# Normalising both head groups in one pass, and the gate's bias row through a matmul

## The edit

`dve_norm` works once a block on both groups (a 4-dimensional view of banks 4 and 5) instead of once a group, and the semaphore `mixa_ok` counts blocks. In `pe_gemv` the bias row comes as one more matmul into the same PSUM bank, float32, one row of ones times the row; `dve_mod` then does the multiply alone, from PSUM. The row is loaded to one partition and not to 128. All tables of order are new; of them the lines of the changed steps are shown.

```diff
 PE_AT = {
...
-    "mixt": (range(0, 8), [31, 43, 69, 81, 99, 117, 127, 137]),
-    "mod": (range(4, 12), [4, 24, 42, 50, 83, 111, 116, 126]),
...
+    "mixt": (range(0, 8), [30, 43, 66, 84, 99, 110, 128, 137]),
+    "mod": (range(4, 12), [4, 26, 48, 54, 79, 111, 116, 126]),
-    "pv": (range(0, 64), [9, 11, 12, 13, 14, 15, 16, 23, 28, 32, 33, 34, 37, 38, 39, 40, 44, 46, 48, 51, 53, 55, 56, 57, 61, 63, 68, 70, 71, 73, 75, 76, 79, 82, 84, 86, 89, 93, 94, 96, 98, 100, 101, 102, 105, 106, 107, 108, 114, 118, 119, 121, 122, 123, 124, 125, 128, 129, 130, 131, 132, 133, 134, 135]),
...
+    "pv": (range(0, 64), [7, 9, 10, 11, 13, 15, 16, 20, 27, 29, 31, 34, 36, 38, 40, 41, 44, 45, 46, 47, 51, 55, 57, 59, 62, 63, 65, 69, 70, 72, 77, 78, 81, 83, 87, 88, 89, 92, 93, 94, 98, 100, 104, 105, 106, 107, 108, 109, 115, 117, 120, 121, 122, 123, 124, 125, 127, 129, 130, 131, 132, 133, 134, 135]),
...
 ACT_AT = {
...
 DVE_AT = {
...
-    "dmod": (range(4, 12), [2, 8, 15, 21, 37, 56, 61, 64]),
-    "mixc": (range(0, 8), [11, 20, 29, 38, 46, 57, 60, 65]),
-    "norm": (range(0, 16), [4, 7, 13, 14, 24, 25, 31, 32, 43, 44, 47, 48, 58, 59, 62, 63]),
...
-    "x1": (range(0, 1), [66]),
...
+    "dmod": (range(4, 12), [2, 8, 15, 21, 35, 51, 53, 56]),
+    "mixc": (range(0, 8), [9, 13, 24, 33, 42, 50, 54, 57]),
+    "norm": (range(0, 8), [3, 12, 22, 31, 40, 44, 52, 55]),
...
+    "x1": (range(0, 1), [58]),
 POOL_AT = {
...
@@ -207,6 +207,7 @@
         modc2 = sb("modc2", [128, 24], F32)
         BIAS = sb("bias", [128, 8], F32)
         MBR0 = sb("MBR", [128, 512], F32)
+        ONES32 = sb("ones32", [128, 128], F32)
         sinks = vecs[:, V_SINK:V_SINK + 8]
         DEN = sb("den", [128, 2, 4], F32)
         RI = sb("ri", [128, 2, 4], F32)
@@ -234,7 +235,7 @@
         ropeS = carve(XA, 53248, 4096, F32)
         gst = RF[:, 1, :].bitcast(BF16)[:, 0:1024].rearrange("p (m n) -> p m n", m=16)
         masks = carve(XA, 57344, 1024, BF16, "p (m n) -> p m n", m=4)
-        MBR = [MBR0[:, :], carve(XA, 63488, 2048, F32)]
+        MBR = [MBR0[0:1, :], carve(XA, 63488, 2048, F32)[0:1, :]]
         actT = XA[:, :].bitcast(BF16).rearrange("p (c n) -> p c n", c=32)
         LXB = [carve(XB, i * 4160, 4144, F32, "p (s n) -> p s n", s=4) for i in range(2)]
         XC = [carve(XB, 8320, 4096, F32), STG[:, 3, :]]
@@ -325,8 +326,11 @@
             pe.wait_ge(d_modw[MOD_BUF[n]], 16 * MODW_USE[n])
             wt = MODW[MOD_BUF[n]].rearrange("p (k n) -> p k n", k=8)
             for k in range(8):
-                ins = pe.matmul(bank(b), lhsT=siluB[:, k, :], rhs=wt[:, k, :], start=k == 0, stop=k == 7)
-            ins.then_inc(gemv_ok, 1)
+                pe.matmul(bank(b), lhsT=siluB[:, k, :], rhs=wt[:, k, :], start=k == 0, stop=False)
+            u = MB_IDX[n]
+            pe.wait_ge(d_mbr[u % 2], 16 * (u // 2 + 1))
+            pe.wait_ge(ones32_ok, 1)
+            pe.matmul(bank(b), lhsT=ONES32[0:1, :], rhs=MBR[u % 2], start=False, stop=True).then_inc(gemv_ok, 1)
         def pe_gemc2(pe, n, b):
@@ -443,7 +447,7 @@
             if c == 0:
                 pe.wait_ge(p_ok, GROUP[m][-1] // 2 + 1)
                 if m >= 2:
-                    pe.wait_ge(mixa_ok, m - 1)
+                    pe.wait_ge(mixa_ok, i)
                 if m >= 3 and g == 1:
                     pe.wait_ge(mixc_ok, i)
@@ -454,7 +458,7 @@
         def pe_mixT(pe, i):
-            pe.wait_ge(mixa_ok, 2 * i + 2)
+            pe.wait_ge(mixa_ok, i + 1)
             bb = bank(5).bitcast(BF16)
             for c in range(4):
                 ins = pe.transpose(out=bb[:, c * 128:(c + 1) * 128], in_=MIXS[i % 2][:, c * 128:(c + 1) * 128], identity=ident[:])
@@ -567,13 +571,13 @@
                         pe.wait_ge(mixl_ok, 4)
                         pe.wait_ge(mixc_ok, 2)
                     else:
-                        pe.wait_ge(mixa_ok, 15)
+                        pe.wait_ge(mixa_ok, 8)
                     pe_out(pe, c)
             pe.wait_ge(fs_ok, 8)
             pe.wait_ge(modadd, 8)
             pe.transpose(out=bank(7)[0:32, 0:128], in_=FS[:, :], identity=identf[:]).then_inc(fst_tr, 1)
-            pe.wait_ge(mixa_ok, 16)
+            pe.wait_ge(mixa_ok, 8)
             pe.wait_ge(mixc_ok, 8)
             for t in range(2, 6):
                 pe_out(pe, t)
@@ -806,30 +810,25 @@
                 dve.wait_ge(modadd, n - 3)
                 dve.scalar_tensor_tensor(out=modc2[:, j:j + 4], in0=modc2[:, 8 + j:12 + j], scalar=1.0, in1=vecs[:, V_GM + j - 8:V_GM + j - 4], op0=ALU.add, op1=ALU.mult).then_inc(mod_ok, 1)
                 return
-            u = MB_IDX[n]
             dst = (gg1 if n < 6 else gg2)[:, (n % 2) * 512:(n % 2) * 512 + 512]
-            dve.wait_ge(d_mbr[u % 2], 16 * (u // 2 + 1))
-            dve.tensor_tensor(out=MBR[u % 2], in0=bank(b), in1=MBR[u % 2], op=ALU.add).then_inc(modadd, 1)
-            dve.wait_ge(modadd, n - 3)
-            dve.tensor_tensor(out=dst, in0=MBR[u % 2], in1=dst, op=ALU.mult).then_inc(mod_ok, 1)
+            dve.tensor_tensor(out=dst, in0=bank(b), in1=dst, op=ALU.mult).then_inc(modadd, 1)
         def dve_mixc(dve, i):
             dve.wait_ge(mixt_ok, i + 1)
             dve.wait_ge(gemv_ok, 2)
             dve.tensor_copy(out=mixT[:, 0:4, i * 128:(i + 1) * 128], in_=bank(5).bitcast(BF16)[:, 0:512].rearrange("p (c n) -> p c n", c=4)).then_inc(mixc_ok, 1)
-        def dve_norm(dve, m):
-            i, g = m // 2, m % 2
-            o = bank(4 + g)[:, 0:260].rearrange("p (j n) -> p j n", j=4)
-            dve.wait_ge(pv_ok, 4 * m + 4)
-            dve.tensor_tensor(out=DEN[:, g, :].unsqueeze(2), in0=o[:, :, 64:65], in1=sinks[:, 4 * g:4 * g + 4].unsqueeze(2), op=ALU.add).then_inc(den_ok, 1)
-            dve.wait_ge(den_ok, m + 1)
-            dve.reciprocal(out=RI[:, g, :], in_=DEN[:, g, :]).then_inc(rec_ok, 1)
-            dve.wait_ge(rec_ok, m + 1)
+        def dve_norm(dve, i):
+            o = PS[2][:, :].rearrange("p (g x) -> p g x", g=2)[:, :, 0:260].rearrange("p g (j n) -> p g j n", j=4)
+            dve.wait_ge(pv_ok, 8 * i + 8)
+            dve.tensor_tensor(out=DEN[:, :, :].unsqueeze(3), in0=o[:, :, :, 64:65], in1=sinks.rearrange("p (g j) -> p g j", g=2).unsqueeze(3), op=ALU.add).then_inc(den_ok, 1)
+            dve.wait_ge(den_ok, i + 1)
+            dve.reciprocal(out=RI[:, :, :], in_=DEN[:, :, :]).then_inc(rec_ok, 1)
+            dve.wait_ge(rec_ok, i + 1)
             if i >= 2:
                 dve.wait_ge(mixt_ok, i - 1)
-            dve.tensor_tensor(out=MIXS[i % 2].rearrange("p (j n) -> p j n", j=4)[:, :, g * 64:(g + 1) * 64], in0=o[:, :, 0:64],
-                              in1=RI[:, g, :].unsqueeze(2).broadcast_to([128, 4, 64]), op=ALU.mult).then_inc(mixa_ok, 1)
+            dve.tensor_tensor(out=MIXS[i % 2].rearrange("p (j g n) -> p g j n", j=4, g=2), in0=o[:, :, :, 0:64],
+                              in1=RI[:, :, :].unsqueeze(3).broadcast_to([128, 2, 4, 64]), op=ALU.mult).then_inc(mixa_ok, 1)
         def dve_rope(dve, j):
             th = ROPE[j][0]
@@ -912,6 +911,7 @@
         def vector_program(dve):
             dve.memset(V[:, :, :, 64:65].rearrange("p b g n -> p (b g) n"), 1.0).then_inc(vones_ok, 1)
             dve.memset(ONES, 1.0).then_inc(ones_ok, 1)
+            dve.memset(ONES32[0:1, :], 1.0).then_inc(ones32_ok, 1)
             for t in range(NTT):
                 dve.wait_ge(a_rstd, t + 1)
@@ -974,7 +974,7 @@
                     dve_norm(dve, c)
                 if what == "x1":
                     dve.wait_ge(modadd, 8)
-                    dve.wait_ge(mod_ok, 6)
+                    dve.wait_ge(mod_ok, 2)
                     dve_x1(dve, c)
                 if what == "rope":
                     dve_rope(dve, c)
@@ -1198,8 +1198,8 @@
             u = MB_IDX[n]
             if u >= 2:
-                sp.wait_ge(mod_ok, u - 1)
-            sp.dma_start(out=MBR[u % 2], in_=modb_d[0:1, n * 512:(n + 1) * 512].broadcast_to([128, 512])).then_inc(d_mbr[u % 2], 16)
+                sp.wait_ge(modadd, u - 1)
+            sp.dma_start(out=MBR[u % 2], in_=modb_d[0:1, n * 512:(n + 1) * 512]).then_inc(d_mbr[u % 2], 16)
         def sync_program(sp):
             sp.dma_start(out=STG[:, :, :].rearrange("p t n -> p (t n)"), in_=x_d[:, 0:4096]).then_inc(d_xa[0], 16)
```

More of the change, by code:

```diff
@@ L67 @@
 PE_AT = {
[L68 to L73, removed]
-    "mixt": (range(0, 8), [31, 43, 69, 81, 99, 117, 127, 137]),
-    "mod": (range(4, 12), [4, 24, 42, 50, 83, 111, 116, 126]),
+    "gate0": (range(1, 4), [6, 61, 86]),
+    "gate1": (range(1, 4), [12, 68, 90]),
+    "gate2": (range(1, 4), [18, 71, 95]),
@@ L76 @@
+    "gate3": (range(1, 4), [32, 75, 96]),
+    "lx0": (range(2, 4), [23, 50]),
+    "lx1": (range(2, 4), [37, 52]),
+    "mixt": (range(0, 8), [30, 43, 66, 84, 99, 110, 128, 137]),
+    "mod": (range(4, 12), [4, 26, 48, 54, 79, 111, 116, 126]),
     "out": (range(0, 2), [136, 138]),
```

(56 more changed lines are left out.)

## The program it belongs to

```python
m = jax.nn.silu(cvec) @ mod_w + mod_b              # 6 * 1024 values: shift1, scale1, gate1, shift2, scale2, gate2
...
s = jnp.einsum('bqkgd,bskd->bkgqs', qi, k) * scale
logits = jnp.concatenate([s, sink_logits(sink, s.shape)], axis=-1)
p = jax.nn.softmax(logits, axis=-1)[..., :S]       # 2 key-value groups of 4 query heads
attn = jnp.einsum('bkgqs,bskd->bqkgd', p, v)
...
mix = jnp.concatenate([attn, lru], axis=-1) @ w_out[l]
x = x + gate1 * rmsnorm(mix, g_post_mix[l])
...
x = x + gate2 * rmsnorm(f, g_post_mlp[l])
```

## Baseline

| | before |
|---|---|
| time, median of 3 runs (lowest to highest) | 466.14 us (465.46 to 466.83) |
| the profiled execution's time | 465.29 us |
| its span on the slowest core | 463.8 us |
| TensorE matmul busy | 391.2 us (84%) |
| VectorE busy | 222.3 us (48%) |
| ScalarE busy | 204.7 us (44%) |
| GpSimd busy | 92.9 us (20%) |
| granted TensorE clock, mean of the slowest core | 0.950 |

### Its profile

The page is one execution under the profiler, slowest core; times in us unless marked ns, Lnnn a source line. Parts: engine busy times, 40 slices in busy tenths (PEclk is TensorE's granted clock), DMA queues, the critical chain, the costliest instruction groups (busy, mean ns, idle before and its releaser), DMA issues.

```text
span 463.8 us, 6911 instructions; the slowest of 8 cores (460.9 to 463.8 us)
## 1 busy us (share of the span) xinstructions
PE 391.2 (84%) x2403; PEld 194.1 (42%) x2403; DVE 222.3 (48%) x297; ACT 204.7 (44%) x343; POOL 92.9 (20%) x102
## 2 busy tenths in 40 slices
PE   0059497988986663998999999999999999999994
PEld 0057373433452321443546444444444444444441
DVE  0244174984889889679765344334430222102221
ACT  0954066656797989348754333333330111110121
POOL 1603045957634432400001001100000000000000
PEclk9998789999999666799999999999999999999999
DMA  8999998851099992968997959999602211222211
GB/s 251 228 172 169 159 169 171 200 74 24 0 152 189 226 183 54 154 210 174 241 176 129 154 99 133 156 171 164 104 2 90 90 47 62 75 93 90 90 47 45
DMA packets 13378, 60.51 MB, mean 130 GB/s; under 512 B 1792, under 2 KB 4512, under 8 KB 8736
## 3 DMA queue, kind: packets, MB, share of 16 engines
q0 software_dynamic: 5584, 35.59, 49.4%
q1 hardware_dynamic: 7760, 24.48, 15.5%
HBM read 86.20 MB, written 9.45 MB: 206 GB/s over the span
## 4 chain that ended last, share of the span: by engine, by line
PE 73%; DMA 11%; ACT 7%; issue 5%; DVE 3%; POOL 0%; DVEq 0%; ACTq 0%; SPq 0%; POOLq 0%
PE ps L605 24%; PE ps L622 24%; DMA RD<-mod_w_p 8%; PE ps L372 5%; PE ps L469 4%; PE ps L401 3%; DMA vecs_s<-vecs 2%; PE ps L433 2%; PE ps L328 2%; PE ps L517 2%; PE ps L452 2%; PE ps L437 1%; PE ps L420 1%; PE ps L481 1%; ACT RF L634 1%
## 5 line engine op out<-in xcount | busy, mean ns | idle before, releaser
L622 PE MATMUL ps<-XB,XA 128*128 128x512 bf16 x512 | 110.7, 379 | 0.0
L622 PEld LDWEIGHTS ps<-XB,XA 128*128 128x128 bf16 x512 | 50.1, 98 | 60.4
L1004 DVE TENSOR_TENSOR XA<-STG 128x512 bf16<-128x512 f32 x64 | 44.2, 691 | 64.6 <-ACT STG L771 64.6
L771 ACT ACTIVATE STG<-ps 128x512 f32<-128x512 f32 x64 | 38.0, 597 | 69.6 <-PE ps L605 68.8
L605 PE MATMUL ps<-RC,RD 128*128 128x512 bf16 x256 | 55.6, 379 | 0.0
L1014 DVE SCALAR_TENSOR_TENSOR STG<-ps,stat,RF 128x1024 f32<-128x1024 f32 x7 | 9.0, 1283 | 81.4 <-ACT stat L795 81.4
L791 ACT ACTIVATE STG<-ps 128x1024 bf16<-128x1024 f32 x7 | 7.2, 1024 | 85.9 <-PE ps L622 85.9
L605 PEld LDWEIGHTS ps<-RC,RD 128*128 128x128 bf16 x256 | 25.0, 98 | 30.2
L605 PE MATMUL ps<-RC,XA 128*128 128x512 bf16 x128 | 28.1, 379 | 1.7 <-DVE RC L910 1.7
L372 PE MATMUL ps<-RC,XA 128*128 128x512 bf16 x128 | 28.6, 379 | 0.4 <-ACT STG L652 0.4
L469 PE MATMUL ps<-XA,RD 128*128 128x512 bf16 x128 | 28.7, 379 | 0.0
(11 more groups left out here) (212 smaller groups left out, 600.2 us busy)
## 6 DMA issues: line engine op xcount, KB each, us to landing
XB<-w_down_p POOLq DMA_DIRECT2D x8, 1024.0 KB, 21.4
XA<-mod_w_p POOLq DMA_DIRECT2D x5, 1024.0 KB, 17.0
XB<-mod_w_p POOLq DMA_DIRECT2D x4, 1024.0 KB, 17.3
RD<-w_up_p POOLq DMA_DIRECT2D x4, 1024.0 KB, 18.0
STG<-x_scratch SPq DMA_DIRECT2D x8, 512.0 KB, 4.0
y<-STG SPq DMA_DIRECT2D x7, 512.0 KB, 2.7
RD<-mod_w_p POOLq DMA_DIRECT2D x3, 1024.0 KB, 31.9
STG<-x_p SPq DMA_DIRECT2D x1, 2048.0 KB, 9.1
```

The source lines that it names most:

```text
L622: ins = pe.matmul(PS[t % 4][:, hf * 512:(hf + 1) * 512], lhsT=actT[:, c, t * 128:(t + 1) * 128], rhs=wdn[:, c, hf * 512:(hf + 1) * 512], s ...
L771: act.activation(out=RL[n % 4], in_=bank(n % 4 if n < 12 else n % 8), func=AF.Relu).then_inc(f_relu, 1)
L1004: dve.tensor_tensor(out=actT[:, c, th * 512:th * 512 + 512], in0=rl, in1=rl, op=ALU.mult).then_inc(f_act, 1)
```

## Measured

The kernel now needs 0.99% more time.

The change makes the kernel slower. It takes 470.45 us (median, 470.00 to 471.19), and the kernel before takes 465.80 us (465.20 to 466.83), each in 6 runs. The ratio is 1.0099, with a 95% interval of 1.0085 to 1.0112.

A forecast was written before the change was run, and what follows sets the result against it. No engine was taken as full throughout 107 to 197 us: TensorE fullest at both ends, VectorE and ScalarE from 160 to 175 us. 466.1 - 3.6 (VectorE saving) + 2.4 (float32 matmuls) = 464.9 us, range 461.3 to 468.0.

The forecast's parts named there:

- The cost of the float32 matmuls: Four 512-column float32 bias matmuls on TensorE in the attention and LRU stage: 2.4 us added in all.
- The early two: First two float32 bias matmuls, where TensorE is full: 0.15 us for the first, mostly taken by gaps; none given for the second.
- The lowered clock: TensorE's reduced granted clock late in the stage: nearly doubles a float32 matmul's 0.75 us, counted as 1.5 us for one.
- what comes ahead of the stage: Time before the attention and LRU stage: the change was said to act only between 107 and 197 us; nothing counted.
- The saving on VectorE: Joint normalisation over six blocks, 3.9 us, plus one gate add, 0.69 us: 4.6 us less, about four fifths counted, 3.6 us.
- The second wait: A block's first value product waits for the whole normalisation before it, not half; other matmuls fill in, counted as nothing.
- The new orders: Orders put other matmuls where the first value product waits for the normalisation; no gain of their own in the sum.
- The rival: ScalarE sets the pace from 130 to 188 us, VectorE's saving buys nothing, float32 matmuls are paid: 468.0 us; slower 0.29.

## Afterwards

### Why the prediction was wrong

The forecast was 464.9 us, a small gain; the measured time is 470.45 us, a loss of 1%. The main cause is the bias row's float32 matmul. With all of the change but that matmul the kernel took 464.5 us, 0.61% less than the kernel before beside it (467.4 us); with it, 0.99% more. The quotient, 1.0099 / 0.9939 = 1.0161, is 7.5 us, or 6.5 to 8.5 us by the two intervals. Four of these matmuls hold TensorE for 1.05 us each, and they make the stage of attention 4.4 us longer.

**The cost of the float32 matmuls was mis-sized: this step failed.** The prediction had 2.4 us for four: 0.75 us for one late one, twice that for the other at a lowered clock, and 0.15 us for the first early one, most of which was to fall into gaps; the second early one isn't in the sum at all, without a reason. Measured, they are 4.2 us of TensorE's time. Three things were off.
- The length at full clock: 1.05 us from its start to the next matmul's, in two instructions, against the 0.75 us scaled up from the 128-column transposes. The Trainium skill, "FP8 and Floating Point Precision", section "TensorE Precision Notes", says that true float32 takes four passes through the array. At the 0.216 us that a bf16 matmul of 512 columns takes in a row of them (8 in 1.89 us, of which the last one is recorded with 0.38 us: 1.51 / 7), an estimate by that page is 0.86 us. The trace agrees in that the float32 form holds TensorE several times as long; it records two instructions and doesn't show the passes singly, and it lies 0.2 us above the estimate.
- The early two were all but free in the sum and are paid in full. With the bias matmul alone in the kernel before, the score matmuls behind the first one came 1.05 us later, and the scans 2.0 us later after two. Between 107 and 130 us TensorE was busy for 20.82 of 23 us. The prediction had read from this that TensorE is the fullest engine there, and didn't carry it into the sum. The gaps that were to take the matmul up didn't: the wait for ScalarE that follows the first one was 1.46 us before and is 1.46 us with the matmul, only 1 us later.
- The lowered clock, which was to double one of them, mostly did not: on the slowest core of the full change the granted clock was 0.51 in the gemv ahead of it (the eight bf16 matmuls that make the gate's row) and 1.00 while it ran, and both late ones took 1.05 us. The doubling itself is real. It fell on one core of the kernel with both parts in the old orders, 2.00 us at a clock of 0.50; over the eight cores of the full change the first late one took 1.05 to 1.23 us.

**A part of the loss lies outside of the sum.** The prediction counted nothing for what comes ahead of the stage. Against the kernel without the bias matmul, the traces show 5.2 us of the 7.5: 4.4 us in the stage and 0.8 us in its later start (medians of the cores). From the output projection on it is 266.0 us in both. The rest isn't located: the time is that of the slowest core, each trace is one execution, and the 7.5 us come from two comparisons. Over the eight kernels, those with the ones row and the bias matmul begin the stage at 101.0 to 102.6 us, the others at 98.9 to 101.3 us. One step of it is the same on all eight cores of each kernel. The value and key projection waits for VectorE after the first bias row, and this wait was 0.7 us before and is 1.1 us in the full change. The difference lies ahead of VectorE's step (line 942 in both), which takes 0.42 us either way but starts 1.98 us after the bias row's first matmul before, and 2.41 us after it in the full change. The waits around 60 us on the slowest core, before and after (who waited for whom: us in total, times, longest):

```profile
PE ps L517 <- DVE XA L942: 0.7, 1, 0.7
```

```profile
PE ps L521 <- DVE XA L942: 1.1, 1, 1.1
```

With the matmul in bf16 it stays at 1.1 us, so the float32 form isn't the cause. What stayed in that kernel and is missing in those with 0.7 us is, among others, the memset of the float32 ones row, the layout with that tile, the one-partition load and the matmul itself. Which of them it is wasn't tried. The rest of the later start (1.9 us in all against the kernel before, 100.2 to 102.1) comes with a granted clock that differs from core to core before the stage (0.81 to 0.93 from 58 to 69 us before, 0.68 to 0.86 after), and one trace a kernel doesn't tell how much of it belongs to the change.

**The saving on VectorE was sized right and was worth nothing.** The joint pass takes 1.06 us a block against the 1.02 us forecast. Four fifths of the saving on VectorE, with that of one gate add, were to come off the time: 3.6 us. Alone in the old orders, the joint normalisation made the kernel 0.31% slower. VectorE then waits for both products (8.0 us in front of the denominators, 3.2 us before), and the next block's product waits for the multiply (1.9 us on the slowest core). Which of the two costs the time isn't shown; in the new orders the first is as long (6.8 to 10.2 us with the joint pass, 3.6 to 4.2 us without) and costs nothing, which points to the second. In the new orders the joint pass is neutral: 0.9939 with it, 0.9940 without. The second wait is the one that the prediction named and counted at nothing; in the orders that came with the change that holds (0.6 to 2.9 us with the joint pass, up to 2.1 us without), but the gain it was set against isn't there either. The step that failed here is the reading of a high busy share of VectorE (12.41 of 15 us) as the bound: less work on it saved no time in either order. That the time hangs on handovers between TensorE, ScalarE and VectorE instead is a reading of the waits, and not shown by a run of its own.

**The new orders were counted at nothing and are the whole gain.** Alone they make the kernel 0.60% faster (0.9940 of the kernel before). What in them does it stays open. So most of the 3.6 us put down to VectorE's shorter work did turn up (2.8 us by the ratio), but from another part: without the bias matmul the forecast would have looked right by luck.

**The rival was named, and its price doesn't follow from its own terms.** It had ScalarE set the pace, VectorE's saving buy nothing and the float32 matmuls paid, two of them at the lowered clock, and came to 468.0 us, 1.9 us above the kernel before. By the prediction's own prices four matmuls, two of them doubled, are 2 x 0.75 + 2 x 1.5 = 4.5 us, which makes 470.6 us. That lies next to the measured 470.45 us, but partly by luck: the matmuls cost 7.5 us in all, the new orders gave 2.8 us back, and nothing here shows ScalarE setting the pace.

**The bf16 form.** With the same matmul in bf16, the next matmul starts 0.33 us after it and the full change takes 465.37 us (0.9987 of the kernel before), 1.1% less than with float32. Even so it costs 0.48% against the add on VectorE (0.9987 / 0.9939, from two comparisons, so 0.2 to 0.7%), of which the stage shows 0.7 us (94.4 against 93.7 us). Moving this cheap step from VectorE to TensorE was a loss in either form.

### What to carry to other kernels

Before a step is moved to TensorE, read what a matmul of exactly its type costs there, and take it in full wherever TensorE is nearly full, gaps or not: a 512-column float32 matmul held it for 1.05 us here, a bf16 one for 0.33 us, and the VectorE add that it replaced took 0.69 us of an engine that had time. Joining two passes that read separate PSUM banks saves instructions, but it also ties the first bank to the second's producer; here 0.5 us a block less work was worth nothing that could be measured. And a change that comes with a new order is to be split: here the order gave 0.6%, the joint pass nothing, and the matmul took 1.6%.

### What the runs showed of the hardware

- A float32 matmul with one row of contraction and 512 columns is recorded as two instructions of some 0.59 and 0.69 us, and the next matmul starts 1.05 us after its first. In bf16 it is one record of 0.39 us, and the next starts 0.33 us after its start. The single row of contraction saves nothing in bf16: matmuls with 128 rows follow each other 0.22 us apart.
- At a granted clock of 0.50, the lower of its two levels, the same float32 matmul held TensorE for 2.00 us and not 1.05. In the full change it ran at 1.00 right behind bf16 matmuls at 0.51 (slowest core).
- TensorE's wait for VectorE between the first bias row's matmuls and the value and key projection was 0.7 us in the four kernels without the gate's bias matmul and 1.1 us in the four with it, on all eight cores, with the same instructions around it. It didn't change with the type of that later matmul; the cause is open.
